# Expert outputs of a mixture-of-experts layer stored as weighted rows in DRAM by an indirect DMA, instead of a weighted scatter on TensorE

### What does this kernel compute?

```python
def hierarchical_moe(h, w_rg, w_re, w_g, w_u, w_d):
    ...
    le = jnp.take_along_axis(le, g_sel[:, None, None], axis=1)[:, 0]
    top_v, top_i = lax.top_k(le, MOE_TOPK)
    w_sel = jax.nn.softmax(top_v, axis=-1) * gate_group[:, None]
    e_ids = g_sel[:, None] * MOE_EXPERTS_PER_GROUP + top_i
    comb = jnp.sum(jax.nn.one_hot(e_ids, MOE_N_EXPERTS, dtype=f32) * w_sel[..., None], axis=1)
    ...
    for e in range(MOE_N_EXPERTS):
        he = jax.nn.silu(t @ w_g[e]) * (t @ w_u[e])
        y = y + comb[:, e:e + 1] * (he @ w_d[e])
```

### Which lines change?

The scatter on PE goes for pairs 0 to 6 and stays for pair 7. In its place:

- DVE keeps a table with two columns for each expert: the token's weight and a row number (token, plus 256 if the expert is its second choice; minus 4096). PE multiplies it with `sel` (`sum_rows`, two matmuls of 4 columns), which gives each slot its weight and its row. DVE copies both out (`name_rows`); an empty slot gets row 4096, which is outside the table in DRAM and dropped.
- ACT scales `y_e` by the slot's weight while it copies the down product. GpSimd then writes the 128 rows of `y_e` (4 KB each) to `y_rows` in DRAM by an indirect DMA and waits until they have landed (`store_rows`). ACT waits for that before it overwrites `y_e`, and DVE before it overwrites the row numbers.
- The rows of pair 7, whose scatter stays on PE, are set to zero: in pair 6, GpSimd clears `y_e`, stores it to pair 7's rows, and only then ACT may copy pair 6's output.
- When pair 6's rows have landed, GpSimd reads the whole of `y_rows` (512 rows of 4 KB, 2 MB) into ring slot 3 (`y_back`), and DVE adds it to `x_tok` in four operations of 1024 columns, ahead of the four adds of pair 7. SP's load of the next layer's mixer chunk 3 waits for that (`s_yadd`).
- Building `selw`, its transposes and its copy go; only the 0/1 selection of pair 7 is turned once.

```diff
+        y_rows = nc.dram_tensor("y_rows", [Y_ROWS, D_MODEL], F32, kind="Internal")
+        y_back = view(ring, Y_SLOT * RING_ELEMS, 2, NT, D_MODEL)
...
+                        if j == Y_SLOT:
+                            sp.wait_ge(s_yadd.sem, s_yadd.at(l, 0))
...
-                def turn_selection(value):
-                    pe.wait_ge(m_selw.sem, value)
+                def sum_rows():
                     for t in range(NT):
-                        last = nc.tensor.transpose(banks[:, 4, t * P:(t + 1) * P], selw[:, t, :], ident)
-                    m_swt.by(last)
+                        last = mm(banks[:, 2, 0:4], sel[:, t, :], tab[:, t, :], start=t == 0, stop=t == NT - 1)
+                    m_ix.by(last)
+                def turn_selection():
+                    for t in range(NT):
+                        last = nc.tensor.transpose(banks[:, 7, t * P:(t + 1) * P], sel[:, t, :], ident)
+                    s_swt.by(last)
...
-                turn_selection(m_selw.at(base, 1))
+                pe.wait_ge(s_tab.sem, s_tab.at(l, 1))
+                sum_rows()
...
                     if not last_pair:
-                        turn_selection(m_selw.at(it, 2))
+                        sum_rows()
+                        if turn_next:
+                            turn_selection()
                         gather(1, range(2))
...
+                    if not last_pair:
+                        return
+                    pe.wait_ge(s_swc.sem, s_swc.at(l, 1))
                     for i in range(4):
                         t, nh = i // 2, i % 2
                         bank = (7, 2)[i % 2]
                         pe.wait_ge(m_yc.sem, m_yc.at(it, nh + 1))
-                        pe.wait_ge(m_xadd.sem, m_xadd.at(it, i - 1))
-                        m_z.by(mm(banks[:, bank, :], selw_t[:, t * P:(t + 1) * P], y_e[:, nh * 512:(nh + 1) * 512],
+                        if i >= 2:
+                            pe.wait_ge(s_xadd.sem, s_xadd.at(l, i - 1))
+                        s_z.by(mm(banks[:, bank, :], sel_t[:, t * P:(t + 1) * P], y_e[:, nh * 512:(nh + 1) * 512],
                                   start=True, stop=True))
...
-                def expert_pair(it):
-                    act.wait_ge(m_swt.sem, m_swt.at(it, 1))
-                    act.wait_ge(m_z.sem, m_z.at(it, 0))
-                    m_swc.by(fn(selw_t, banks[:, 4, 0:SEQ], ACT.Copy))
+                def expert_pair(it, k, ahead=0):
                     act.wait_ge(m_free.sem, m_free.at(it, 2))
                     m_silu.by(fn(silu_g, banks[:, 3, :].rearrange("s (p c) -> s c p", c=FC), ACT.Silu))
                     act.wait_ge(m_ht.sem, m_ht.at(it, 1))
                     m_htc.by(fn(hid_t, banks[:, 3, :].rearrange("p (c s) -> p c s", c=FC), ACT.Copy))
                     act.wait_ge(m_free.sem, m_free.at(it, RING))
+                    act.wait_ge(m_idx.sem, m_idx.at(it, 1))
+                    act.wait_ge(m_yfree.sem, m_yfree.at(it, ahead))
                     for nh in range(2):
-                        m_yc.by(fn(y_e[:, nh * 512:(nh + 1) * 512], banks[:, 5 + nh, :], ACT.Copy))
+                        m_yc.by(fn(y_e[:, nh * 512:(nh + 1) * 512], banks[:, 5 + nh, :], ACT.Copy, scale=slot_w[:, k:k + 1]))
                 with act.Fori(0, inner) as q:
                     for k in range(2):
-                        expert_pair(base + 2 * q + k)
-                for k in range(2):
-                    expert_pair(base + 2 * inner + k)
+                        expert_pair(base + 2 * q + k, k)
+                expert_pair(base + 2 * inner, 0, ahead=1)
+                act.wait_ge(s_swt.sem, s_swt.at(l, 1))
+                s_swc.by(fn(sel_t, banks[:, 7, 0:SEQ], ACT.Copy))
+                expert_pair(base + 2 * inner + 1, 1, ahead=1)
...
-                def select_weighted(c):
-                    for t in range(NT):
-                        for e in range(2):
-                            pos = pos_r[:, t, bass.ds(c + e, 1)]
-                            wgt = comb_r[:, t, bass.ds(c + e, 1)]
-                            last = v.tensor_scalar(selw[:, t, e * SLOTS:(e + 1) * SLOTS], const("slot"), pos, wgt,
-                                                   ALU.is_equal, ALU.mult)
-                    m_selw.by(last)
+                    return last
+                def pair_table(c):
+                    return v.tensor_copy(tab, tab_r[:, :, bass.ds(2 * c, 4)])
+                def name_rows(k, value):
+                    dve.wait_ge(m_ix.sem, value)
+                    for e in range(2):
+                        h = slice(e * SLOTS, (e + 1) * SLOTS)
+                        v.tensor_copy(slot_w[h, k:k + 1], banks[h, 2, 2 * e:2 * e + 1])
+                        last = v.tensor_scalar(slot_row[h, k:k + 1], banks[h, 2, 2 * e + 1:2 * e + 2], NO_ROW, None, ALU.add)
+                    m_idx.by(last)
...
-                        select_weighted(4 * q + 2 * k + 2)
+                        m_sel.by(pair_table(4 * q + 2 * k + 2))
                     dve.wait_ge(m_silu.sem, m_silu.at(it, 1))
                     dve.wait_ge(m_free.sem, m_free.at(it, 4))
                     m_h.by(v.tensor_tensor(hid, silu_g, banks[:, 4, :].rearrange("s (p c) -> s c p", c=FC), ALU.mult))
                     if not last_pair:
-                        for half in range(2):
-                            copy_gathered(half, m_g.at(it, 2 + half + 1))
+                        copy_gathered(0, m_g.at(it, 3))
+                        dve.wait_ge(m_yfree.sem, m_yfree.at(it, 0))
+                        name_rows(1 - k, m_ix.at(it, 2))
+                        copy_gathered(1, m_g.at(it, 4))
+                        return
+                    dve.wait_ge(s_yin, 16 * (l + 1))
+                    for i in range(2):
+                        for t in range(NT):
+                            last = v.tensor_tensor(x_tok[:, t], x_tok[:, t], y_back[:, i, t], ALU.add)
+                        if i == 0:
+                            link(last)
+                    s_yadd.by(last)
+                    dve.wait_ge(s_yadd.sem, s_yadd.at(l, 1))
                     for i in range(4):
                         t, nh = i // 2, i % 2
-                        dve.wait_ge(m_z.sem, m_z.at(it, i + 1))
-                        dve.wait_ge(m_xadd.sem, m_xadd.at(it, i - 3))
+                        dve.wait_ge(s_z.sem, s_z.at(l, i + 1))
                         xs = x_tok[:, t, nh * 512:(nh + 1) * 512]
-                        m_xadd.by(v.tensor_tensor(xs, xs, banks[:, (7, 2)[i % 2], :], ALU.add))
+                        s_xadd.by(v.tensor_tensor(xs, xs, banks[:, (7, 2)[i % 2], :], ALU.add))
...
+                def store_rows(k, n):
+                    pool.indirect_dma_start(
+                        out=y_rows[:, :], out_offset=bass.IndirectOffsetOnAxis(ap=slot_row[:, k:k + 1], axis=0),
+                        in_=y_e, in_offset=None, bounds_check=Y_ROWS - 1, oob_is_err=False).then_inc(s_ysc, 16)
+                    pool.wait_ge(s_ysc, 16 * n)
+                    pool.sem_inc(m_yfree.sem, 1)
+                with pool.Fori(0, inner) as q:
+                    for k in range(2):
+                        it = base + 2 * q + k
+                        passed(m_yc.sem, m_yc.at(it, 2))
+                        store_rows(k, it + 1)
+                it = base + 2 * inner
+                passed(m_idx.sem, m_idx.at(it, 2))
+                nc.gpsimd.memset(y_e, 0.0).then_inc(s_zero, 1)
+                pool.wait_ge(s_zero, l + 1)
+                store_rows(1, it + 1)
+                passed(m_yc.sem, m_yc.at(it, 2))
+                store_rows(0, it + 2)
+                passed(m_free.sem, m_free.at(it, Y_SLOT + 1))
+                pool.dma_start(y_back, y_rows[:, :].rearrange("(k t p) d -> p k t d", k=2, t=NT)).then_inc(s_yin, 16)
```

More of the change, by code:

```diff
@@ L90 @@
 R_EXP = 400
+Y_ROWS = 2 * SEQ
+NO_ROW = 4096.0
+Y_SLOT = 3
 CONSTS = {}
@@ L110, in host_constants @@
     add("head_ones", (i[:, None] // HEAD) == (i[None, :] // HEAD))
-    add("all_ones", np.ones((P, P)))
     add("before", i[:, None] < i[None, :])
@@ L142, in host_constants @@
     add("rank", np.tile(EXPERTS - np.arange(EXPERTS), (P, 1)))
+    add("row", i[:, None] + P * np.arange(NT)[None, :] - NO_ROW)
     return np.concatenate(cols, axis=1)
@@ L222, in build @@
         assert 7 * 3 * SEQ + LIN_HEADS * NT * DIAG <= RT_END + RING_ELEMS - KC * SEQ
-        small = sb("small", 384)
+        small = sb("small", 536)
+        slot_row = sb("slot_row", 2, I32)
         inner_i = sb("inner_i", DEPTH, I32)
@@ L229, in const @@
             return view(cst, off, *(dims or (n,)))
-        ident, head_ones, all_ones, before, swap = (const(n) for n in ("ident", "head_ones", "all_ones", "before", "swap"))
+        ident, head_ones, before, swap = (const(n) for n in ("ident", "head_ones", "before", "swap"))
+        all_ones = const("ones_row")[:, 0:P]
         cos, sin, causal = const("cos"), const("sin"), const("causal")
@@ L271, in build @@
```

(42 more changed lines are left out.)

46 lines of the change are left out of this document (24 added, 22 removed).

### What did one profiled run look like?

One profiled execution on the slowest core, in us unless ns is written; L12 is line 12 of the kernel. 1 busy time (PEld: TensorE's weight loads), 2 busy tenths in 40 slices (PEclk: granted clock), 3 DMA queues, 4 the chain that ended last, 5 costly groups with the idle time before them and its releaser, 6 DMA issues.

```text
span 871.2 us, 13052 instructions
## 1 busy us (share of the span) xinstructions
PE 817.3 (94%) x5520; PEld 470.6 (54%) x5520; DVE 265.1 (30%) x602; ACT 248.6 (29%) x430; POOL 0.2 (0%) x4
## 2 busy tenths in 40 slices
PE   5999989979999999999889899999799999999997
PEld 4788745865444344434267786558643444344432
DVE  3145386133211221122121544850422212221211
ACT  4243777332111021000232329672410210200000
POOL 0000000000000000000000000000000000000000
PEclk9999999978999999999989899999799999999999
DMA  9732113994999975999906021149769999859971
GB/s 381 281 134 86 63 40 132 419 373 191 421 420 421 420 319 239 423 419 421 395 15 225 28 89 50 69 162 420 316 263 419 421 421 404 337 239 422 421 317 49
DMA packets 30622, 241.36 MB, mean 277 GB/s; under 512 B 2032, under 2 KB 2160, under 8 KB 2800
## 3 DMA queue, kind: packets, MB, share of 16 engines
q1 hardware_dynamic: 30144, 239.21, 67.5%
q10 hardware_dynamic: 432, 1.48, 0.4%
HBM read 239.64 MB, written 1.05 MB: 276 GB/s over the span
## 4 chain that ended last, share of the span: by engine, by line
PE 80%; ACT 9%; DVE 7%; issue 2%; DMA 1%; DVEq 0%; SPq 0%
PE banks L875 26%; PE banks L899 13%; PE banks L524 13%; PE banks L911 7%; PE banks L666 6%; PE banks L831 6%; PE banks L533 3%; DMA ring<-in_mixer_weights_dram 1%; ACT L1027 1%; PE banks L563 1%; ACT L1030 1%; ACT n_buf L1131 1%; PE banks L687 1%; PE banks L885 1%; ACT att_buf L1084 1%
## 5 line engine op out<-in xcount | busy, mean ns | idle before, releaser
L524 PE MATMUL banks<-work,ring 128*128 128x256 f32 (+1 forms) x608 | 141.3, 394 | 3.6 <-DMA ring<-in_mixer_weights_dram 2.3
L524 PEld LDWEIGHTS banks<-work,ring 128*128 128x128 f32 (+1 forms) x608 | 116.3, 193 | 27.6 <-issue 7.3
L899 PE MATMUL banks<-ring,work 128*64 128x512 f32 x512 | 113.4, 595 | 1.6 <-ACT work L1148 1.6
L875 PE MATMUL banks<-ring,work 128*64 128x512 f32 x512 | 111.6, 594 | 2.5 <-DVE work L1467 2.5
L875 PE MATMUL banks<-att_buf,work 128*64 128x512 f32 x384 | 84.2, 594 | 0.0
L875 PEld LDWEIGHTS banks<-ring,work 128*64 128x64 f32 x512 | 36.4, 137 | 75.7 <-issue 75.7
L831 PEld LDWEIGHTS banks<-work,n_buf 128*128 128x128 f32 x512 | 64.2, 201 | 23.9 <-issue 22.7
L831 PE MATMUL banks<-work,n_buf 128*128 128x128 f32 x512 | 71.0, 291 | 1.0 <-DVE work L1402 1.0
L899 PEld LDWEIGHTS banks<-ring,work 128*64 128x64 f32 x512 | 35.5, 137 | 67.6 <-issue 65.9
L1467 DVE TENSOR_TENSOR work<-banks,par_all 128x512 f32<-128x512 f32 x32 | 21.9, 690 | 145.2 <-PE banks L831 144.4
L911 PE MATMUL banks<-work 128*128 128x512 f32 x128 | 62.1, 607 | 1.7 <-ACT work L1151 1.5
(11 more groups left out here) (203 smaller groups left out, 670.5 us busy)
## 6 DMA issues: line engine op xcount, KB each, us to landing
ring<-in_w_exp_down_dram SPq DMA_DIRECT2D x32, 2048.0 KB, 10.2
ring<-in_w_exp_gate_dram SPq DMA_DIRECT2D x16, 2048.0 KB, 10.0
att_buf<-in_w_exp_gate_dram SPq DMA_DIRECT2D x16, 2048.0 KB, 10.8
ring<-in_w_exp_up_dram SPq DMA_DIRECT2D x16, 2048.0 KB, 13.1
ring<-in_mixer_weights_dram SPq DMA_DIRECT2D x10, 2048.0 KB, 9.9
att_buf<-in_w_exp_up_dram SPq DMA_DIRECT2D x8, 2048.0 KB, 13.3
work<-in_w_exp_up_dram SPq DMA_DIRECT2D x8, 2048.0 KB, 16.2
ring<-in_mixer_weights_dram SPq DMA_DIRECT2D x12, 1024.0 KB, 5.6
```

What stands on the lines that cost most here:

```text
L524: last = mm(banks[0:width, unit_bank[u], i * SEQ:(i + 1) * SEQ], w[:, c, f0 + i * P:f0 + i * P + width], h_t[:, c, :], start=c == 0, stop= ...
L875: last = mm(banks[r0:r0 + SLOTS, bank, :], xg[:, row, r0:r0 + SLOTS], w[:, e, c, :], start=j % 2 == 0 and c == 0, stop=j % 2 == 1 and c == ...
L899: last = mm(banks[r0:r0 + SLOTS, 5 + nh, :], hid_t[:, row, r0:r0 + SLOTS], w[:, e, c, nh * 512:(nh + 1) * 512], start=row == 0, stop=row = ...
```

### How fast was the old version?

| | |
|---|---|
| launches, median of 3 | 872.33 us (867.49 to 873.76) |
| profiled execution, span from first to last instruction | 871.2 us |
| PE busy | 817.3 us, 94% of the span |
| DVE, ACT, GpSimd busy | 30%, 29%, 0% |
| DMA | 241.36 MB, mean 277 GB/s; about 420 GB/s where it runs without pause |

### What happened to the run time?

Change in run time: -3.5%.

The changed kernel takes 841.2 us (median of 4, 840.36 to 842.84) against 871.93 us: the ratio is 0.9654 with a 95% interval of 0.9626 to 0.9682. That is 3.5% faster, where 4.3% was forecast. The profiled execution spans 839.7 us, 31.5 us less than before.

| | layer 0 mixture | between | layer 1 mixture |
|---|---|---|---|
| before | 202.88 to 436.34: 233.5 | 198.3 | 634.61 to 868.11: 233.5 |
| after | 201.66 to 427.36: 225.7 | 193.6 | 620.97 to 836.63: 215.7 |
| gain | 7.8 | 4.7 | 17.8 |
| forecast | 18.8 | 0 | 18.8 |

A forecast was written before the change was run, and what follows sets the result against it. PE was taken to bound the mixtures, weights only just ahead; afterwards weights, stores and read back would end last. 18.8 us less per layer, 37.6 off the 871.2 us span, plus 1.1 around it: 834.7 us, range 823 to 851.

The forecast's parts named there:

- PE's part: Mixture pairs 0 to 6 on PE: from 29.23 to 25.75 us each; PE alone would end a layer 24.1 us earlier.
- The flow of weights: Mixture DMA: weights, stores and read back run without pause, 199.2 us, landed at 408.7; stage ends 18.8 us earlier per layer.
- The read back: End of each mixture: reading 2.1 MB back costs the DMA engines 4.98 us and takes 15 us to land.
- The chain: Pair 7: two stores and the read back in a row, 25 to 31 us, ending just under the forecast end.
- the prediction's own sign of being wrong: End of a layer: DVE idle long after PE has finished would show the forecast wrong; no size given.
- rival 2: End of mixture: three transfers in a row end last, 838 to 840, or 855 or so with slower landings; chance 0.20.
- the forecast's case: End of each mixture: weights, stores and read back together end last, 829 to 840 us; chance 0.52.
- The clock: Pair 7: waits for last chunks halve PE's clock; down product half and scatter take up to 5 us more per layer.
- Stores in the loop: Pairs' row stores during the mixture: up to 28 us of landing cost nothing; 5 to 8 us expected for pair 7's two.
- Rival 1: Mixture DMA: extra transfers cost the weights nothing, falling into gaps or overlapping; 824 to 828 us; chance 0.15.
- Rival 3: End of mixture: three transfers in a row, each landing above 17 us, make the kernel slower; 891 at 20; chance 0.06.
- Rival 4: Mixture DMA: mixed traffic of 4 KB rows lowers the rate; at 400 GB/s 855 us; chance 0.07.

The follow-up runs named there:

- e3: Changed kernel without read back, its adds and the indirect stores of pairs 0 to 6 (outputs left out): 820.1 us, ratio 0.9404.
- e2: Changed kernel without the read back, DVE's adds of it and SP's wait, stores kept (outputs of pairs 0 to 6 left out): 823.1 us, ratio 0.9444.
- e4: Changed kernel with each layer's row table zeroed beforehand in layer 0's mixer, without pair 6's clearing and zero store: 838.2 us, ratio 0.9623.
- The idle store: Changed kernel plus one indirect store of 128 slots in layer 1's mixer, while the DMA engines are nearly idle: 841.5 us.
- f1: Kernel before, padded with eight matmuls of 4 columns behind the last pair of each layer: 867.1 us, ratio 0.9941.
- e6: Changed kernel with the read back issued by SP, behind the last down chunk and ahead of the next mixer chunks: 832.9 us, ratio 0.9549.
- e5: Changed kernel with the next layer's mixer loads held until the read back landed, and row tables zeroed beforehand: 828.1 us, ratio 0.9504.

### Why was the prediction right or wrong?

**PE's part: right.** 25.75 us a pair, and 209.3 us for a mixture limited by PE alone, are measured (the profile after, and e3). `sum_rows` took 0.34 us and made the gather behind it 0.11 us longer (in pair 1 of layer 0), where 0.44 us were taken from the router's small matmuls.

**The flow of weights: right within 2 us.** The engines run without pause; pair 3's last chunk came 0.4 us after PE wanted it (forecast: 0.6 before); pair 7's came 405.32 - 201.66 = 203.7 us behind the start, forecast between 200.8 and 205.8. Layer 1 gained 17.8 of 18.8 us. That GpSimd's transfers are paid for by the weights is shown by e2 and e3. The Trainium skill (DMA: Bandwidth & Descriptors, Issuing engines are not separate DMA queues) says that transfers run on the same 16 engines and interleave, whichever engine started them. The trace agrees: with GpSimd's queue beside SP's the total stayed at 418 to 424 GB/s. PE's waits for loads in pair 7 were smaller than the 5 us named: 0.3 and 2.2 us in layer 0.

**The read back: the term that failed.** The 15 us taken "for the read back" were 21.6 us in layer 0 and 12.7 in layer 1, and for the stores I took 5 to 8 where 8.1 to 9.4 were measured. The chain, forecast at 25 to 31 us for its three transfers, took 8.1 + 8.7 + 21.6 = 38.4 us in layer 0 and 30.2 in layer 1. The place of the error is the sentence on the flow's work, "it ends at 208.1 + 199.2 = 407.3, landed at 408.7": it let the flow end there with the read back in it, though SP goes straight on with 4 MB of mixer chunks 0 to 2 in layer 0, and those share the engines with the read back. I had those loads in view for chunk 3 only. The adds of the read back began 215.6 us behind the stage's start, where the forecast had 205.8: 9.8 of the 11.0 us that layer 0 lacks. (The four adds of 1024 columns, 4.6 us by the row and 4.8 in the prediction's end of 417.1, took 4.8.) It is the prediction's own sign of being wrong, DVE idle at the end of a layer. e1, which holds those loads back, gives 215.1 us, 18.4 us less than before, against the 18.8 of the forecast. So rival 2 decided layer 0, though with one slow transfer in place of three of the same length, and the forecast's case held in layer 1: there the chain and the flow end level (e4), and the read back's adds began 207.4 us behind the start. At 841.2 us the result lies just outside the forecast's own 829 to 840, and inside the range; that it lies so near owes 5.9 us to stretches that the sum left alone, without which it would be 847.

**The fixed cost of a transfer.** The Trainium skill (DMA: Bandwidth & Descriptors, Anatomy of one DMA) fits 2.0 us plus the bytes at 436 GB/s, an estimate of 2.6 us for a store. The idle store took 3.8 us, those beside the weights 8.4, and the chain was not hidden: the measurements decide.

**The clock: named under rival 2, and left out of the sum.** Rival 2 gave up to 5 us a layer for it. PE's clock in three stretches at the end of layer 0 (columns as in the earlier trace rows):

```profile
405.00:411.00 6.00, 5.35 (x16) 1.44 (x16) 0.00 (x0) 0.20 (x1) 0.00 (x0) 0.72 0.98 410
411.00:417.00 6.00, 1.96 (x4) 0.68 (x4) 0.00 (x0) 2.55 (x4) 0.00 (x0) 0.98 0.94 387
417.00:422.00 5.00, 0.00 (x0) 0.00 (x0) 4.71 (x4) 0.00 (x0) 0.00 (x0) 0.50 0.06 25
```

The granted clock is 0.50 in the stand ahead of the last two scatter matmuls, and those took 3.75 us in place of 1.96. So the four adds of pair 7 took 422.05 to 427.36, 5.3 us, where the sum had 3.55: 1.8 us. In layer 1 the stand was short, the same two took 1.95 us, and the adds 3.5 us:

```profile
833.95 1.95 PE L939 MATMUL banks<-work 128*128 128x512 f32 x4 [0.62 <-DVE x_buf L1559]
```

The slow half of the down product (5.35 us) lay beside the read back in both layers and was hidden.

**Outside the stages: not foreseen.** 5.9 of the 31.5 us. f1 shows that the 4.7 us between the mixtures, the stand of 4.1 us and what follows it, were not the changed work; the 1.2 us of the start lie within what that stretch differs by from run to run. Against the padded kernel before, 867.1 us, the change brings 1 - 841.2 / 867.1 = 3.0%.

Sum: 37.6 forecast, less 11.0 in layer 0 and 1.0 in layer 1, plus 5.9 outside, makes 31.5 us.

**The other rivals.** Stores in the loop held nobody up (28 us of room, 9.4 used). Rival 1 did not occur. Rival 3 would have needed 17 us for each of the three transfers; the mean was 12.8 in layer 0. Rival 4 fails on the rate, which kept 418 to 424 GB/s.

### What carries over to other kernels?

When work moves from an engine to the DMA engines, follow every transfer that the issuing queue sends behind the last one you care about: a transfer on another queue shares with it, and holding back loads that aren't urgent (one wait on SP) was worth 8 us here. A chain of transfers that wait for one another is to be priced with landings measured beside the real load, 8.4 us for a quarter of a megabyte here, not with those of an idle chip, 3.8 us. And compare stages, not only whole times: variants of one kernel differed by 3 to 6 us in stretches where their work was the same.

### What did the runs show beyond that?

The kernel before takes 0.6% less time with eight small matmuls that nobody uses, put behind the last pair of each layer, and the 4.6 us gained between the mixtures lie at one stand of PE some 40 us behind them. And PE's clock did not follow its idle time alone: behind 2.2 us of idle, half of the last down product of the changed kernel's layer 0 took 5.35 us in place of 3.65, behind 0.5 us (e2, e6) it took 3.65, but in layer 1 of e5 it took 3.65 behind 2.66 us too:

```profile
810.74 3.65 PE L926 MATMUL banks<-ring,work 128*64 128x512 f32 x16 [2.66 <-DMA ring<-in_w_exp_down_dram]
```
